# Expert token rows from memory: an indirect row load and a transpose in place of one-hot products

## What was changed

The scaled tokens are stored to a scratch tensor in HBM (256 rows of 8 KB) once in each layer. For pairs 1 to 7, PE first computes the numbers of the 128 rows that the pair's slots hold (products of the one-hot matrix with a column of token numbers, after the gather of pair 0 and ahead of gate and up of expert 0), and GpSimd loads these rows by an indirect DMA into one of the two halves of `htok`. PE then turns the rows with transposes instead of multiplying by the one-hot matrix. The five rounds of a pair, formerly all ahead of down, are split: two ahead of down, and three after the first three quarters of down. Pair 0 is gathered as before. If some expert has more than 64 tokens, a later part (`build_moe_rest`, behind a branch) loads `htok` back first.

```diff
@@ -2019,33 +2024,50 @@
             pe.wait_ge(hot_first, 1)
             pe.wait_ge(act_clear, 1)
 
-            def gather(pair):
-
-                if pair:
-                    pe.wait_ge(hot_ready, 1)
-                wait(pe, c_evac, 8 * combined[0])
-                wait(pe, g_act, 3 * pair)
-                wait(pe, g_dve, 2 * pair)
-                for r in range(ROUNDS):
-                    if r in (2, 4):
-                        pe.wait_ge(g_act, 3 * pair + r // 2)
-                    if r == 3:
-                        pe.wait_ge(g_dve, 2 * pair + 1)
-                    if r < 4:
+            def gather_round(pair, r):
+
+
+                if r == 0:
+                    wait(pe, c_evac, 8 * combined[0])
+                    wait(pe, g_act, 3 * pair)
+                    wait(pe, g_dve, 2 * pair)
+                    if pair:
+                        pe.wait_ge(rows_in[pair % 2], 16 * ((pair + 1) // 2))
+                if r in (2, 4):
+                    pe.wait_ge(g_act, 3 * pair + r // 2)
+                if r == 3:
+                    pe.wait_ge(g_dve, 2 * pair + 1)
+                if r < 4:
+                    if pair == 0:
                         pe.wait_ge(token_scaled, 2 * (r // 2) + 2)
-                        for j in range(4):
-                            k = 4 * r + j
-                            for tt in range(2):
-                                mm = pe.matmul(p_x[:, r % 2, j * 2 * CAP:(j + 1) * 2 * CAP],
-                                               htok[:, tt, k * P:(k + 1) * P], hot[:, tt, 2 * pair:2 * pair + 2, :],
-                                               start=tt == 0, stop=tt == 1)
-                    else:
-                        pe.wait_ge(hotq_ready, pair + 1)
+                    for j in range(4):
+                        k = 4 * r + j
+                        out = p_x[:, r % 2, j * 2 * CAP:(j + 1) * 2 * CAP]
+                        if pair:
+                            mm = pe.transpose(out, htok[:, pair % 2, k * P:(k + 1) * P], b.ident[:])
+                            continue
                         for tt in range(2):
-                            mm = pe.matmul(p_x[:, 0, tt * P:(tt + 1) * P], hotq[:, tt], b.ident[:],
-                                           start=True, stop=True)
-                    mm.then_inc(g_ready, 1)
-                gathered[0] = pair + 1
+                            mm = pe.matmul(out, htok[:, tt, k * P:(k + 1) * P], hot[:, tt, 0:2, :],
+                                           start=tt == 0, stop=tt == 1)
+                else:
+                    pe.wait_ge(hotq_ready, pair + 1)
+                    for tt in range(2):
+                        mm = pe.transpose(p_x[:, 0, tt * P:(tt + 1) * P], hotq[:, tt].rearrange("p e n -> p (e n)"),
+                                          b.ident[:])
+                mm.then_inc(g_ready, 1)
+                if r == ROUNDS - 1:
+                    gathered[0] = pair + 1
+
+            def row_numbers():
+
+
+                pe.wait_ge(hot_ready, 1)
+                pe.wait_ge(token_ready, 1)
+                for pair in range(1, PAIRS):
+                    for tt in range(2):
+                        mm = pe.matmul(p_t[:, 1, pair:pair + 1], hot[:, tt, 2 * pair:2 * pair + 2, :],
+                                       token[:, tt:tt + 1], start=tt == 0, stop=tt == 1)
+                mm.then_inc(rows_counted, 1)
 
             def gate_up(j):
 
@@ -2068,12 +2090,14 @@
 
             def turn(j):
                 pe.wait_ge(u_ready, j + 1)
+                if j == 0:
+                    pe.wait_ge(rows_ready, 1)
                 wait(pe, t_evac, j)
                 for q in range(4):
                     mm = pe.transpose(p_t[:, q, :], act_g[:, j % 2, q * P:(q + 1) * P], b.ident[:])
                 mm.then_inc(t_ready, 1)
 
-            def down(j):
+            def down(j, after=lambda q: None):
                 pe.wait_ge(t_evac, j + 1)
                 wait(pe, d_act, j)
                 wait(pe, d_dve, j)
@@ -2084,6 +2108,7 @@
                         mm = pe.matmul(p_d[rows, cb % 2, :], uT[:, j % 2, q, :], w[:, cb * NB:(cb + 1) * NB],
                                        start=q == 0, stop=q == 3)
                     mm.then_inc(ring.used, 1)
+                    after(q)
 
             def combine(pair):
 
@@ -2104,18 +2129,23 @@
 
 
             gathered, combined = [0], [0]
-            gather(0)
+            for r in range(ROUNDS):
+                gather_round(0, r)
+            row_numbers()
             for j in range(E):
                 if j:
                     turn(j - 1)
                 gate_up(j)
+                rounds = []
                 for kind, n in between(j):
-                    if kind == "gather":
-                        gather(n)
+                    if kind == "combine":
+                        combine(n)
                     else:
-                        combine(n)
+                        rounds = [(n, r) for r in range(ROUNDS)]
+                for n, r in rounds[:2] if j else rounds:
+                    gather_round(n, r)
                 if j:
-                    down(j - 1)
+                    down(j - 1, after=lambda q: gather_round(rounds[0][0], q + 2) if rounds and q < 3 else None)
             turn(E - 1)
             down(E - 1)
             combine(E // 2 - 1)
@@ -2172,15 +2202,32 @@
             pool.memset(act_g[0:C], 0.0).then_inc(act_clear, 1)
             pool.wait_ge(hot_first, 1)
 
-            for pair in range(PAIRS):
-                if pair == 1:
-                    pool.wait_ge(hot_ready, 1)
+            def weighted(pair):
                 wait(pool, g_ready, ROUNDS * pair)
                 for tt in range(2):
                     g = gates[:, tt, 2 * pair:2 * pair + 2].rearrange("p (e o) -> p e o", o=1)
                     ins = pool.tensor_tensor(hotq[:, tt], hot[:, tt, 2 * pair:2 * pair + 2, :],
                                              g.broadcast_to([P, 2, CAP]), ALU.mult)
                 ins.then_inc(hotq_ready, 1)
+
+            def rows_load(pair):
+                pool.wait_ge(g_ready, ROUNDS * max(pair - 2, 0) + 4)
+                pool.indirect_dma_start(htok[:, pair % 2, :], None, d["htok"],
+                                        bass.IndirectOffsetOnAxis(ap=rows_at[:, pair:pair + 1], axis=0)
+                                        ).then_inc(rows_in[pair % 2], 16)
+
+            weighted(0)
+            pool.wait_ge(token_scaled, 4)
+            pool.dma_start(d["htok"].rearrange("(a p) n -> p a n", p=P), htok[:]).then_inc(tokens_stored, 16)
+            pool.wait_ge(hot_ready, 1)
+            pool.wait_ge(tokens_stored, 16)
+            pool.wait_ge(rows_ready, 1)
+            rows_load(1)
+            rows_load(2)
+            for pair in range(1, PAIRS):
+                weighted(pair)
+                if pair + 2 < PAIRS:
+                    rows_load(pair + 2)
 
         @block.vector
         def _(dve):
@@ -2244,6 +2291,9 @@
             one_hot(0, 2).then_inc(hot_first, 1)
             one_hot(2, E).then_inc(hot_ready, 1)
 
+            link(dve.tensor_reduce(token[:, 0:1], b.before[:], AX.X, ALU.add))
+            link(dve.tensor_scalar(token[:, 0:1], token[:, 0:1], -1.0, float(P - 1), ALU.mult, ALU.add))
+            dve.tensor_scalar(token[:, 1:2], token[:, 0:1], float(P), None, ALU.add).then_inc(token_ready, 1)
             link(dve.tensor_scalar(over[:], placed[:], float(CAP), None, ALU.is_ge))
             dve.tensor_reduce(over_n[:], flat(over[:]), AX.X, ALU.add).then_inc(over_summed, 1)
 
@@ -2273,6 +2323,8 @@
                                 ).then_inc(d_dve, 1)
 
             evacuate_gathered(0)
+            dve.wait_ge(rows_counted, 1)
+            dve.tensor_copy(rows_at[:, 1:PAIRS], p_t[:, 1, 1:PAIRS]).then_inc(rows_ready, 1)
             for j in range(E):
                 dve.wait_ge(silu, j + 1)
                 dve.tensor_tensor(act_g[C:P, j % 2, :], act_g[C:P, j % 2, :], p_gu[C:P, j % 2, :], ALU.mult
@@ -2325,6 +2377,7 @@
...
                 pe.wait_ge(act_clear, 1)
+                pe.wait_ge(tokens_in, 16)
```

More of the change, by code:

```diff
@@ L1967, in build_moe @@
     uT = b.sb(f"uT{l}", [P, 2, 4, CAP], inner)
+    token = b.sb(f"token_no{l}", [P, 2], inner)
+    rows_at = inner.enter_context(nc.sbuf_tensor(f"rows_at{l}", [P, E // 2], mybir.dt.int32))
     f = b.mixT[:, 0:HP, :].rearrange("p k t -> p (k t)")
@@ L1983, in build_moe @@
     own_dve, act_clear = S("own_dve"), S("act_clear")
+    token_ready, rows_counted, rows_ready, tokens_stored = (
+        S("token_ready"), S("rows_counted"), S("rows_ready"), S("tokens_stored"))
+    rows_in = [S(f"rows_in{i}") for i in range(2)]
     PAIRS = E // 2
@@ L2327, in build_moe_rest @@
     c_ready, c_evac, own_dve, act_clear = S("comb_ready"), S("comb_evac"), S("own_dve"), S("act_clear")
+    tokens_in = S("tokens_in")
     def if_over(eng):
@@ L2336, in _ @@
             with if_over(sp):
```

(2 more changed lines are left out.)

## The computation

```python
def moe_ffn(h, router_w, router_b, w_gate, w_up, w_down):
    gates = route_grouped_top2(h, router_w, router_b).astype(h.dtype)
    out = jnp.zeros_like(h)
    for e in range(N_EXPERTS):
        u = jax.nn.silu(h @ w_gate[e]) * (h @ w_up[e])
        out = out + gates[:, e:e + 1] * (u @ w_down[e])
    return out
...
        tokens = (rms_norm(x, norm_ffn[l]) * (1 + sc2) + sh2).reshape(-1, D_MODEL)
...
        f = moe_ffn(tokens, router_w, router_b, exp_w_gate[l], exp_w_up[l], exp_w_down[l])
        n_lat = x.shape[0] * seq
        x = x + gt2 * f[:n_lat].reshape(x.shape)
```

## The kernel as it stood

| what | value |
|---|---|
| median of three runs | 2385.75 us |
| profiled execution | 2389.98 us, span 2388.4 us |
| PE busy | 2186.8 us (92%) |
| DVE, ACT, POOL busy | 879.1, 446.9, 206.6 us |
| gate and up products (L2063) | 447.4 us |
| down products (L2084) | 226.6 us |
| one-hot gather (L2039) | 123.9 us |
| combine (L2100) | 127.6 us |
| loads of expert weights | 384 of 1024.0 KB, 18.4 us from issue to landing |
| HBM traffic | 727.03 MB read, 42.40 MB written |

### Its profile

How to read it: one execution, slowest core, us unless ns; L and a number is a source line. 1 busy time by engine, 2 the same in 40 slices (tenths; PEclk the granted TensorE clock), 3 DMA queues, 4 the chain that set the end, 5 groups by cost and what they waited for, 6 DMA issues and landing times. The chain is left out here.

```text
span 2388.4 us, 31783 instructions
## 1 busy us (share of the span) xinstructions
PE 2186.8 (92%) x12668; PEld 1183.0 (50%) x12668; DVE 879.1 (37%) x1859; ACT 446.9 (19%) x891; POOL 206.6 (9%) x401
## 2 busy tenths in 40 slices
PE   7998999999989887888989999999699899999996
PEld 2443344344334445667864444443488754444433
DVE  2045444687757963452121222221321212222222
ACT  2133222222211124430021111110110211111100
POOL 0003222223200001220000000000000000000000
PEclk8898999999979899988999999999899899999999
DMA  9957999998978964819449999999813399999995
GB/s 404 368 220 279 355 351 366 390 349 338 350 275 326 412 253 150 285 39 370 141 162 402 421 421 421 421 421 422 354 55 140 114 405 421 421 421 421 421 421 210
DMA packets 126768, 771.29 MB, mean 323 GB/s; under 512 B 34096, under 2 KB 36096, under 8 KB 39728
## 3 DMA queue, kind: packets, MB, share of 16 engines
q1 hardware_dynamic: 118384, 734.62, 76.4%
q0 software_dynamic: 7184, 34.14, 4.0%
q10 hardware_dynamic: 1072, 0.74, 0.1%
HBM read 727.03 MB, written 42.40 MB: 322 GB/s over the span
## 5 line engine op out<-in xcount | busy, mean ns | idle before, releaser
L2063 PE MATMUL p_gu<-ring,hg 128*64 128x512 f32 x2048 | 447.4, 594 | 4.2 <-DMA ring<-in_experts 4.2
L556 PE MATMUL p_in<-arena 128*128 128x512 f32 (+1 forms) x736 | 291.4, 541 | 6.5 <-DVE rkv L860 6.5
L2063 PEld LDWEIGHTS p_gu<-ring,hg 128*64 128x64 f32 x2048 | 144.7, 137 | 284.0 <-issue 283.8
L2084 PE MATMUL p_d<-ring,uT 128*64 128x512 f32 x1024 | 226.6, 595 | 1.9 <-ACT uT L2148 1.9
L556 PEld LDWEIGHTS p_in<-arena 128*128 128x128 f32 x736 | 134.7, 191 | 170.4 <-issue 165.2
L2278 DVE TENSOR_TENSOR act_g<-act_g,p_gu 64x512 f32<-64x512 f32 x32 | 22.1, 692 | 449.6 <-ACT act_g L2161 449.6
L492 PE MATMUL p_mod<-arena,scol 128*32 128x512 f32 x1088 | 143.3, 610 | 6.7 <-DMA arena<-in_mod_w 6.7
L2084 PEld LDWEIGHTS p_d<-ring,uT 128*64 128x64 f32 x1024 | 71.9, 137 | 137.8 <-issue 134.0
L2100 PE MATMUL p_x<-comb,mixT 128*128 128x256 f32 x512 | 127.6, 392 | 12.2 <-DVE x L2264 5.9
L2039 PEld LDWEIGHTS p_x<-mixT,htok 128*128 128x128 f32 x1024 | 120.8, 197 | 13.7 <-issue 11.4
L2039 PE MATMUL p_x<-mixT,htok 128*128 128x128 f32 x1024 | 123.9, 283 | 2.1 <-DVE mixT L2242 2.1
(11 more groups left out here) (380 smaller groups left out, 2265.8 us busy)
## 6 DMA issues: line engine op xcount, KB each, us to landing
ring<-in_experts SPq DMA_DIRECT2D x384, 1024.0 KB, 18.4
arena<-in_mod_w SPq DMA_DIRECT2D x176, 1024.0 KB, 8.7
arena<-in_w_in SPq DMA_DIRECT2D x35, 1024.0 KB, 7.9
ring<-in_w_out SPq DMA_DIRECT2D x16, 1024.0 KB, 26.1
ring<-in_f_out SPq DMA_DIRECT2D x16, 1024.0 KB, 26.8
scratch_rec<-rec POOLq DMA_DIRECT2D x7, 2180.0 KB, 13.5
arena<-scratch_rec SPq DMA_DIRECT2D x4, 3592.0 KB, 13.3
rec_rc<-scratch_rec SPq DMA_DIRECT2D x4, 3592.0 KB, 16.8
```

The lines of the kernel that those rows point to most:

```text
L556: mm = pe.matmul(p_in[:, bank, 0:cols.stop - cols.start], wring[:, slot, k * P:(k + 1) * P], hT[:, k, cols], start=k == 0, stop=k == KT - 1)
L2063: mm = pe.matmul(p_gu[side * C:side * C + C, j % 2, :], hg[:, (j // 2) % 2, k, (j % 2) * CAP:(j % 2 + 1) * CAP], w[side][:, kk * NB:(kk + ...
L2084: mm = pe.matmul(p_d[rows, cb % 2, :], uT[:, j % 2, q, :], w[:, cb * NB:(cb + 1) * NB], start=q == 0, stop=q == 3)
```

## Forecast, written ahead of the run

The prediction took the DMA's weight stream to bound the expert layers, with PE close behind. It summed 2386 + 35 (row loads) + 8 (row numbers) - 5 (DMA dip closing) = 2424 us, range 2404 to 2442 us.

## Timing with the edit

New time over old: 1.0136, so slower.

The kernel with the change takes 2413.72 us (median of 4 runs, 2412.64 to 2419.24) against 2385.12 us before (4 runs, 2382.53 to 2390.53): a ratio of 1.0136, 95% interval 1.0114 to 1.0158, 28.6 us more. The profiled executions have spans of 2412.7 and 2388.4 us.

A forecast was written before the change was run, and what follows sets the result against it.

The forecast's parts named there:

- Which of the two limits decides: Both expert layers: DMA decides, as one expert's loads take 29.9 us at 421 GB/s against PE's round of about 29.4 us.
- PE's saving: Gathers and turns of the pairs: some 4.9 us less PE work a pair, 69 us over fourteen, none expected in the time.
- The bytes: Seven row loads per layer, 14.7 MB in two layers, share the saturated DMA engines: 35 us at 421 GB/s.
- dips of the DMA: While pair 1 is gathered, the DMA runs at 404 instead of 421 GB/s; this should close in both layers, 5 us.
- The store: Writing 2.1 MB per layer falls where the ring is full and the DMA idle, and costs little.
- The row numbers: 14 tiny products per layer ahead of gate and up of expert 0 hold the stream back 4 us per layer, 8 us.
- The rival: Expert layers: engines not full, stream speeds up with PE; 69 us go, 8 come, about 2325 us; chance of faster 0.11.

## Afterwards

### Why the prediction was right, and which terms were off

**The main cause: the weight stream saturates the DMA engines, and fourteen row loads were added to it.** In both expert parts, from some 20 us after the first gate and up on, the engines run at a share of 1.01 and 421 GB/s, before and after. With the row loads taken out of the changed kernel and all else left in, it took 2385.5 us, the time before the change; with only such loads added to the old kernel, it took 2410.6 us against 2386.47, against 2413.72 us for the whole change. The prediction named this mechanism and gave 2424 us; measured were 2413.72 us, 28.6 more than before where 38 were forecast.

**Which of the two limits decides: held, on a reading that was too wide.** The prediction set PE's round of 29.4 us against 29.9 us of loads for an expert. Two rounds late in layer 1 of the kernel before, from turn to turn (start, us, instruction):

```profile
2242.10 0.66 PE L2073 MATMUL p_t<-ident,act_g 128*128 128x128 f32 x4
2271.53 0.66 PE L2073 MATMUL p_t<-ident,act_g 128*128 128x128 f32 x4
```

29.4 us is the round with a gather only; the next, with a combine, ends at 2301.56 us and takes 30.0. Their mean is 29.7 us, so the stream was slower by 0.2 us an expert, 3 us a layer. The run with half the weight bytes shows the same: the old kernel's expert parts took 481.5 us there, 484.3 with the full stream.

**PE's saving is real and almost none of it reaches the time: held.** The prediction put it at 4.9 us a pair, 69 us in all, and expected none of it in the time. The trace shows 4.9 us for an even expert (15.0 to 10.0 us); with half the weight bytes the changed kernel took 2318.55 us and the old one 2373.76 us, so 55 us were there to be had. With the whole stream, PE instead stood idle 72.6 us for weights ahead of gate and up, where it was 4.2 us: typically 1.33 us before a quarter that uses 3.65 us of PE and 4.98 us of DMA. The 69 us were too high even for a kernel bound by PE: pair 1 has no down to be mixed with and its gather only went from 7.84 to 4.84 us, and the row numbers take some back.

**The bytes: right in kind, a little too dear.** The prediction had 35 us for 14.7 MB at 421 GB/s, less 5 us for dips of the DMA that would close: 30 us. Plain loads of the same size alone made the two expert parts 13.0 and 14.0 us longer, 27 us. What the prediction had as one dip is two gaps in the stream, and they say why. Layer 1, the 8 us from the first gate and up and the 42 us after them; before, after, the changed kernel without row loads, the old kernel with plain loads:

```profile
1901.80:1909.80 8.00, 8.00 (x39) 2.78 (x40) 0.95 (x3) 1.67 (x2) 0.76 (x2) 1.00 0.40 153
1909.80:1951.80 42.00, 42.00 (x230) 19.36 (x228) 5.34 (x11) 6.25 (x14) 0.76 (x2) 1.00 0.96 398
1912.23:1920.23 8.00, 8.00 (x39) 2.76 (x40) 0.17 (x1) 0.00 (x0) 2.71 (x4) 1.00 0.62 215
1920.23:1962.23 42.00, 39.77 (x186) 14.35 (x184) 5.34 (x11) 6.24 (x14) 1.74 (x3) 0.96 1.01 421
1900.03:1908.03 8.00, 8.00 (x39) 2.76 (x40) 0.17 (x1) 0.00 (x0) 0.74 (x2) 1.00 0.38 146
1908.03:1950.03 42.00, 39.77 (x194) 14.49 (x192) 5.34 (x11) 6.24 (x14) 0.76 (x2) 1.00 1.01 422
1911.75:1919.75 8.00, 8.00 (x39) 2.80 (x40) 0.95 (x3) 1.67 (x2) 1.30 (x3) 1.00 0.71 273
1919.75:1961.75 42.00, 42.00 (x230) 19.37 (x228) 5.34 (x11) 6.24 (x14) 1.31 (x3) 1.00 1.01 420
```

The last three numbers of a row are the clock, the DMA share and GB/s. In the 42 us the dip at pair 1 (398 GB/s, worth 2.3 us) closes in all three other runs: without row loads by PE's shorter gather alone. This is the one place seen where PE's saving gave time back, and it pays for the later start: without row loads the two expert parts start 5 us later and end up only 0.3 us longer than before. The gap in the first 8 us was not in the prediction. The first extra loads go out there while the ring has hardly a slot to fill (215 and 273 GB/s in place of 153), so 1.2 us of them in the change, and 2.3 us in the run with plain loads, meet idle engines. Layer 0 is alike (142 and 395 GB/s before, 220 and 422 after, 142 and 413 without row loads, where the dip closes for the most part, and 265 and 422 with plain loads). As an estimate from these rates over both layers, the change costs 35 us of bytes, less 2.7 in the first gap, less 4.9 in the dip, plus 5.0 for the starts: 32 us, where 31.9 were measured. For the plain loads the same sum gives 25.5 us, where 27.0 were measured. The store fell before the stream's start, as expected: it was issued at 1902.2 us in layer 1, and the first gate and up, which frees the first slot, began at 1912.2 us.

The Trainium skill's page "HBM Reference", section Specifications (TRN2), says that a core streaming alone reaches about 425 GB/s, more than its share of a pair, held by its 16 DMA engines. This trace agrees: 421 GB/s at a share of 1.01 in the stretches where the ring had slots to fill.

**The row numbers: right in kind, too dear by 3 us.** The prediction had 4 us per layer ahead of the first gate and up, from 0.28 us for one such product that stood alone. The 28 records of the fourteen products took 3.18 us in a row, and the fifth round of pair 0 got shorter; the start of the expert part grew by 2.8 and 2.3 us, 5 us in all. That this delay goes to the end undiminished was shown with the products computed three times: the start came 10.3 and 10.4 us later, and the parts became 10.5 and 11.3 us longer.

**The remainder.** The two expert parts are 31.9 us longer; the medians differ by 28.6 us. In the profiled executions 6.6 us lie ahead of the first expert part, where the change edits nothing. The first count product came at 1217.64 to 1220.98 us in the three kernels without the change and at 1213.69 to 1216.70 in the four with it, one profile of each. Between 1000 and 1060 us the granted clock was 0.77 in the profile before and 0.97 in that after, which is part of it; whether the rest is more than the spread between executions is not shown. So the forecast of 38 us was high by about 3 us for the bytes and 3 us for the row numbers, and another 3 us lie outside the expert parts, which it did not foresee.

**The rival fell.** It said that the engines were not full and that the stream would speed up with PE, 2325 us in all. The rate stayed at 421 GB/s when PE asked sooner; what grew was the time from issue to landing of a weight load, from a median of 18.4 to 26.6 us over the whole run. Row loads are not needed for that: between 2100 and 2200 us it was 19.2 us before, 27.4 after and 27.1 in the changed kernel without them.

### What to carry to other kernels

When two engines are within a few us of each other in a stage, an engine at 99% busy says little; look at the DMA share and GB/s of the stretch, and for waits of 1 us that PE has just ahead of the last products. Then weigh a change that trades arithmetic for bytes by the stream's rate (here 2.5 us for each row load of 1.049 MB, against 4.9 us of PE that nobody waited for), and count in full what delays the stream's first request. Look for gaps in the stream as well: bytes that fall into one cost nothing, and closing one is all that a faster PE was seen to give back here. A run with the stream cut in half shows what the arithmetic part would be worth elsewhere.

### What the runs showed of the hardware

- PE's clock can fall while PE has no idle time. In the run with 84 records of one-column products in a row (13.3 us), PE worked without a gap from 1216.42 us, through the gather, these products and the gate and up after them. Its granted clock was 1.00 from 1222 to 1230 us, and 0.50 from 1232 to 1244 us; these are the levels of 2.4 and 1.2 GHz. The gate and up took 16.64 us in place of 13.95. Layer 1 of this run shows the same (13.54 and 16.41 us). With 28 such records the stretch of 3.1 us had 1.00 and the gate and up after it took 13.95 us.
- A clock loss of another kind comes one expert later in the changed kernel. In the short rounds of pair 1 PE was busy 3.47 of 5.7 us, and gate and up of expert 1 then took 15.26 us, at a granted clock of 0.91. It doesn't come each time: in layer 1 of the run without row loads the same product took 13.95 us after the same rounds. No run shows what decides it.
- The two DMA queues don't wait in one line. Under the saturated stream a row load of 1.05 MB issued by GpSimd landed after 10.0 us, and a weight load of the same size after 27.4 us (medians from 2100 to 2200 us, after). The Trainium skill's page "DMA: Bandwidth & Descriptors", section Queues, rings and completion order, says that each DMA engine takes turns, packet by packet, between the queues that have work. The landing times agree: the row load does not wait for the weights queued before it. The long landing of the weights is not its doing: without any row load it was 27.1 us in the same stretch. What the row load takes is a part of the rate: the weights' queue moved 40.09 MB in these 100 us, and 42.02 MB without row loads.
- The indirect load of 128 rows of 8 KB lands nearly as fast as a plain one here (10.0 us, against 9.4 us for the plain load in the experiment); its issue takes GpSimd about 1 us (0.94 to 1.05), that of the plain one 0.60 us.
